# Decay masks moved from GpSimd products into the exponents by matmuls, in the gated DeltaNet passes of a hybrid encoder block

## The diff under test

The mask products of GpSimd go. The matmul that makes an exponent gets a second one that accumulates onto it: a constant fp32r matrix (`never`, -32768 where the inclusive mask is zero) through a stationary identity (`to_bank`), 512 columns wide, so that the exponential gives the inclusive masked decay (`d_incl`). A third matmul, after that exponential, adds -32768 on the diagonal (`no_diagonal`), and a second exponential gives the strict one (`d_strict`); the key products wait for it, as they overwrite the banks. The constants are made once by VectorE. The sum of the two directions stays at the end of a pass, but its scaling, square, sum and epsilon (`squares_of_result`) move to the middle of the next pass, and the root, norm, transpose and gate of the result move later too; the query scale gets three buffers. In the last level of the inverse and in its start, the two directions are joined in one instruction for each half of the partitions (four instructions of 64x256 become two of 64x512). `residual(g, 1)` goes ahead of a column split, `add_power(h, 5)` ahead of `new_values(g, 3)` on VectorE, and `solved(g, 0)` ahead of `key_products(h)` on TensorE. GpSimd makes the gates of head h+1 once the first powers of head h are transposed.

```diff
@@ -178,6 +178,7 @@
         pwT = deltanet.take(2, TT, P)
+        no_diagonal = sb("no_diagonal", [P, P], F32R)
         pw_c = sb("pw_c", [P, 2, TT, HB])[:, :, :, :]
@@ -198,6 +199,10 @@
         sz = [in_xs.take(S), sz1]
+        to_bank = rounded("to_bank", MIXER_FLOATS + deltanet.at, P)
+        assert deltanet.at + 2 * P <= AT_KEPT and behind.at + P <= behind.floats
+        never = [rounded("never_fwd", MIXER_FLOATS + deltanet.at + P, P),
+                 rounded("never_bwd", MIXER_FLOATS + AT_KEPT + KD * S + behind.at, P)]
         whi = [rounded("whi0", at_whi, KD, P), sb("whi1", [P, KD, P], F32R)[:, :, :]]
@@ -206,7 +211,7 @@
         rt = sb("rt", [P, 2, TT])
-        rq = sb("rq", [P, 2, TT])
+        rq = sb("rq", [P, 3, TT])
         r2 = sb("r2", [P, TT])
@@ -578,21 +583,12 @@
                 if h:
-                    pool.wait_ge(s("masked"), 4 * h)
+                    pool.wait_ge(s("decay_ps"), 2 * h)
+                    pool.wait_ge(s("pw0_ps"), 2 * h)
                 for d, m in ((FWD, upper_incl), (BWD, lower_incl)):
...
                         .then_inc(s("gmask_ready"), 1)
-
-            def masks(h):
-                if h:
-                    pool.wait_ge(s("qkd_ready"), 2 * h)
-                for d, strict, incl in ((FWD, upper_strict, upper_incl), (BWD, lower_strict, lower_incl)):
-                    pool.wait_ge(s("decay_ready"), 2 * h + d + 1)
-                    pool.tensor_tensor(d_strict[:, d], decay[:, d], wide(strict[:, :].unsqueeze(1), [P, TT, P]),
-                                       ALU.mult).then_inc(s("masked"), 1)
-                    pool.tensor_tensor(d_incl[:, d], decay[:, d], wide(incl[:, :].unsqueeze(1), [P, TT, P]),
-                                       ALU.mult).then_inc(s("masked"), 1)
@@ -601,13 +597,12 @@
             gate_masks(0)
-            for h in range(BH):
-                masks(h)
-                if h < BH - 1:
-                    gate_masks(h + 1)
+            for h in range(1, BH):
+                gate_masks(h)
             pool.wait_ge(s("silu_qkv"), BH)
-            pool.wait_ge(s("masked"), 4 * BH)
+            pool.wait_ge(s("decay_ps"), 2 * BH)
+            pool.wait_ge(s("ss_ps"), BH)
             pool.iota(t_i, [[1, DW]], base=-(TT - 1) * P, channel_multiplier=-1).then_inc(s("pool_setup"), 1)
@@ -723,12 +718,12 @@
                         pe.wait_ge(s("raw_ready"), 3 * h)
+                        if h >= 4:
+                            pe.wait_ge(s("ybT_ready"), h - 3)
                     elif part == 1:
...
                     pe.wait_ge(s("raw_ready"), 3 * h + 1)
-                    if h >= 3:
-                        pe.wait_ge(s("ybT_ready"), h - 2)
                 project(part_of_head(h, part), part % 2, 12 * half, 12 * half + 12)
@@ -745,6 +740,7 @@
                             pe.wait_ge(s("raw_ready"), 3 * BH)
+                            pe.wait_ge(s("ybT_ready"), BH - 3)
                         elif part == 1:
@@ -807,11 +803,21 @@
                 pe.wait_ge(s("gmask_ready"), 2 * h + d + 1)
+                if h == 0 and d == FWD:
+                    pe.wait_ge(s("exponents_ready"), 4)
                 mm(bank(6 + d), (lower_strict if d == FWD else upper_strict)[:, :],
-                   gmask[:, d].rearrange("p t i -> p (t i)")).then_inc(s("decay_ps"), 1)
+                   gmask[:, d].rearrange("p t i -> p (t i)"), True, False)
+                mm(tiles_of(6 + d), to_bank, wide(never[d].unsqueeze(1), [P, TT, P]), False, True)\
+                    .then_inc(s("decay_ps"), 1)
+
+            def strict_decays(h):
+                for d in (FWD, BWD):
+                    pe.wait_ge(s("decay_ready"), 2 * h + d + 1)
+                    mm(tiles_of(6 + d), no_diagonal[:, :], wide(to_bank.unsqueeze(1), [P, TT, P]), False, True,
+                       skip_group_check=True).then_inc(s("strict_ps"), 1)
             def key_products(h):
-                pe.wait_ge(s("decay_ready"), 2 * h + 2)
+                pe.wait_ge(s("strict_ready"), 2 * h + 2)
                 qk = qkv[h % 2][:, 0:2, :].rearrange("p w (t i) -> p w t i", t=TT)
@@ -946,7 +952,7 @@
                     if g + 3 < BH:
-                        pe.wait_ge(s("raw_ready"), 3 * (g + 3) + 1)
+                        pe.wait_ge(s("raw_ready"), 3 * (g + 3) + 3)
                     else:
@@ -966,10 +972,11 @@
                 norms(h)
+                strict_decays(h)
                 keys_by_token(h)
+                if h:
+                    solved(g, 0)
                 key_products(h)
-                if h:
-                    solved(g, 0)
                 ahead_part(0, 0)
@@ -985,8 +992,6 @@
                 ahead_part(1, 1)
-                if h >= 2:
-                    result_to_features(h - 2, 0)
                 grow(h, 1)
@@ -1006,6 +1011,8 @@
                     from_state(g, 3)
+                if h >= 2:
+                    result_to_features(h - 2, 0)
                 proj_z(h, 1)
@@ -1347,9 +1354,16 @@
             def decays(h):
+                if h:
+                    se.wait_ge(s("qkd_ready"), 2 * h)
                 for d in (FWD, BWD):
                     se.wait_ge(s("decay_ps"), 2 * h + d + 1)
-                    A(decay[:, d].rearrange("p t i -> p (t i)"), bank(6 + d), ACT.Exp).then_inc(s("decay_ready"), 1)
+                    A(d_incl[:, d], tiles_of(6 + d), ACT.Exp).then_inc(s("decay_ready"), 1)
+
+            def strict_decays(h):
+                for d in (FWD, BWD):
+                    se.wait_ge(s("strict_ps"), 2 * h + d + 1)
+                    A(d_strict[:, d], tiles_of(6 + d), ACT.Exp).then_inc(s("strict_ready"), 1)
@@ -1398,12 +1412,11 @@
+                strict_decays(h)
                 se.wait_ge(s("k_tok_ps"), h + 1)
...
                 A(rt[:, :, :], ss[:, :, :], ACT.Sqrt).then_inc(s("rt_ready"), 1)
-                if h >= 2:
-                    root_of_result(h - 2)
                 ahead_part(0)
@@ -1416,6 +1429,8 @@
                 evac_powers(h, 3)
+                if h >= 2:
+                    root_of_result(h - 2)
                 ahead_part(2)
@@ -1682,6 +1697,11 @@
                 cols_to_lo_part(m)
+            V.tensor_copy(to_bank, ident[:, :]).then_inc(s("exponents_ready"), 1)
+            V.tensor_scalar(no_diagonal[:, :], ident[:, :], -32768.0, None, ALU.mult).then_inc(s("exponents_ready"), 1)
+            for d, m in ((FWD, upper_incl), (BWD, lower_incl)):
+                V.tensor_scalar(never[d], m[:, :], 32768.0, -32768.0, ALU.mult, ALU.add)\
+                    .then_inc(s("exponents_ready"), 1)
@@ -1788,9 +1808,9 @@
                     .then_inc(s("scalars_ready"), 1)
-                V.reciprocal(rq[:, b, :], rt[:, 0, :]).then_inc(s("scalars_ready"), 1)
+                V.reciprocal(rq[:, h % 3, :], rt[:, 0, :]).then_inc(s("scalars_ready"), 1)
                 dve.wait_ge(s("scalars_ready"), 8 * h + 7)
-                V.tensor_scalar(rq[:, b, :], rq[:, b, :], BDH ** -0.5, None, ALU.mult)\
+                V.tensor_scalar(rq[:, h % 3, :], rq[:, h % 3, :], BDH ** -0.5, None, ALU.mult)\
                     .then_inc(s("scalars_ready"), 1)
@@ -1798,24 +1818,23 @@
                 for d in (FWD, BWD):
-                    dve.wait_ge(s("masked"), 4 * h + 2 * d + 1)
+                    dve.wait_ge(s("strict_ready"), 2 * h + d + 1)
                     for t in range(TT):
...
                 for d in (FWD, BWD):
-                    dve.wait_ge(s("masked"), 4 * h + 2 * d + 2)
+                    dve.wait_ge(s("decay_ready"), 2 * h + d + 1)
                     V.tensor_tensor(qkd[h % 2][:, d], kq[:, :, 0, :], d_incl[:, d], ALU.mult)\
...
                 dve.wait_ge(s("pT_made"), 2 * h + 2)
-                for d in (FWD, BWD):
-                    for rows in HALVES:
-                        last = V.tensor_tensor(tT_c[rows, d], pwT[rows, d, :, rows],
-                                               wide(ident[rows, rows].unsqueeze(1), [HB, TT, HB]), ALU.add)
+                for rows in HALVES:
+                    last = V.tensor_tensor(tT_c[rows], pwT[rows, :, :, rows],
+                                           wide(ident[rows, rows].unsqueeze(1).unsqueeze(1), [HB, 2, TT, HB]), ALU.add)
                 last.then_inc(s("tT_ready"), 1)
@@ -1825,10 +1844,9 @@
                 else:
-                    for d in (FWD, BWD):
-                        for rows in HALVES:
-                            last = V.tensor_tensor(tT[h % 2][rows, d, :, rows], tT_c[rows, d],
-                                                   blocks_of(7, 256 * d)[rows], ALU.add)
+                    for rows in HALVES:
+                        last = V.tensor_tensor(tT[h % 2][rows, :, :, rows], tT_c[rows],
+                                               bank(7).rearrange("p (d t i) -> p d t i", d=2, t=TT)[rows], ALU.add)
                     last.then_inc(s("tT_ready"), 1)
@@ -1880,8 +1898,10 @@
                 V.tensor_tensor(yb, o_dir[:, FWD], o_dir[:, BWD], ALU.add).then_inc(s("tail"), 1)
+
```

(28 more changed lines are left out.)

## The computation

```python
def gated_delta_rule_chunked(q, k, v, g, beta):
    n = S // CHUNK
    ...
    gc = jnp.cumsum(chunks(g[..., None])[..., 0], axis=-1)
    incl = jnp.tril(jnp.ones((CHUNK, CHUNK), dtype=bool))
    strict = jnp.tril(jnp.ones((CHUNK, CHUNK), dtype=bool), -1)
    gdiff = gc[..., :, None] - gc[..., None, :]
    decay = jnp.where(incl, jnp.exp(jnp.where(incl, gdiff, 0.0)), 0.0)
    kb = kc * bc[..., None]
    a_mat = jnp.where(strict, jnp.einsum('bhnid,bhnjd->bhnij', kb, kc) * decay, 0.0)
    rhs = jnp.concatenate([vc * bc[..., None], kb * jnp.exp(gc)[..., None]], axis=-1)
    sol = lax.linalg.triangular_solve(a_mat, rhs, left_side=True, lower=True, unit_diagonal=True)
    qk = jnp.einsum('bhnid,bhnjd->bhnij', qc, kc) * decay
    ...
    def step(state, inp):
        u_i, w_i, qk_i, qd_i, kd_i, gl_i = inp
        v_new = u_i - jnp.einsum('bhcd,bhde->bhce', w_i, state)
        o_i = jnp.einsum('bhcd,bhde->bhce', qd_i, state) + jnp.einsum('bhij,bhje->bhie', qk_i, v_new)
        state = state * gl_i[..., None, None] + jnp.einsum('bhcd,bhce->bhde', kd_i, v_new)
        return state, o_i
    ...

def gated_deltanet_branch(qkv, z, a_f, a_b, b_f, b_b, conv_w, ...):
    qkv = jax.nn.silu(centred_depthwise_conv(qkv, conv_w))
    q, k, v = jnp.split(qkv, 3, axis=-1)          # 8 heads of 128
    q = l2_normalize(q.reshape(shp)) * (B_HEAD_DIM ** -0.5)
    k = l2_normalize(k.reshape(shp))
    ...
    o_f = gated_delta_rule_chunked(q, k, v, g_f, beta_f)
    o_b = flip(gated_delta_rule_chunked(flip(q), flip(k), flip(v), flip(g_b), flip(beta_b)))
    o = rms_norm(o_f + o_b, norm_w) * jax.nn.silu(z.reshape(shp).astype(jnp.float32))
    ...

def reference(x, ...):                            # x (1, 512, 1024)
    h = rms_norm(x, norm1_w)
    proj = h @ w_in
    y_a = dilated_attention_branch(qa, ka, va)
    y_b = gated_deltanet_branch(...)
    merged = sigmoid(gate_a) * (y_a @ w_branch_a) + sigmoid(gate_b) * (y_b @ w_branch_b)
    x = x + merged @ w_out
    x = x + moe_ffn(rms_norm(x, norm2_w), ...)    # top 4 of 32 experts
    return rms_norm(x, norm_f_w)
```

## Where the time went without the edit

| what | value |
|---|---|
| median of 3 runs | 2258.16 us (2256.45 to 2278.23) |
| the profiled execution's own time | 2256.55 us |
| span of its profile | 2254.7 us |
| granted TensorE clock, mean | 0.953 |
| TensorE busy | 2048.2 us (91%) |
| VectorE busy | 1661.7 us (74%) |
| ScalarE busy | 1192.3 us (53%) |
| GpSimd busy | 188.9 us (8%) |
| stretch 190.00 to 243.48 us, in one pass | TensorE 48.91, VectorE 33.00, ScalarE 18.72, GpSimd 0.00 us busy |
| stretch 247.80 to 258.00 us, start of the next pass | TensorE 8.08, VectorE 9.47, ScalarE 1.59, GpSimd 4.41 us busy |

### Profiler output for the unedited kernel

How to read it: one execution, slowest core, us unless ns; L and a number is a source line. 1 busy time by engine, 2 the same in 40 slices (tenths; PEclk the granted TensorE clock), 3 DMA queues, 4 the chain that set the end, 5 groups by cost and what they waited for, 6 DMA issues and landing times.

```text
span 2254.7 us, 32659 instructions
## 1 busy us (share of the span) xinstructions
PE 2048.2 (91%) x12909; PEld 1646.9 (73%) x12909; DVE 1661.7 (74%) x1744; ACT 1192.3 (53%) x1055; POOL 188.9 (8%) x223
## 2 busy tenths in 40 slices
PE   6898899998998999877999999999999999999980
PEld 5777777777665887755888787778787788787760
DVE  3666677767666333359888989888989898998974
ACT  4333333332344222325676777777777777777751
POOL 1111111110000000001010101000101001010002
PEclk8999999998999999878999999999999999999995
DMA  4111111110112235226999999999999999999965
GB/s 116 30 39 39 39 39 39 39 30 2 48 42 71 71 94 192 101 103 242 333 380 367 370 377 364 367 359 375 365 387 361 379 370 375 376 382 371 363 245 196
DMA packets 165073, 498.04 MB, mean 221 GB/s; under 512 B 11959, under 2 KB 85815, under 8 KB 132183
## 3 DMA queue, kind: packets, MB, share of 16 engines
q1 hardware_dynamic: 153463, 454.82, 55.6%
q0 software_dynamic: 6912, 25.17, 3.0%
q10 hardware_dynamic: 4608, 16.78, 1.8%
HBM read 475.76 MB, written 20.97 MB: 220 GB/s over the span
## 4 chain that ended last, share of the span: by engine, by line
PE 37%; DVE 27%; DMA 23%; ACT 7%; issue 6%; SPq 0%; DVEq 0%; POOL 0%; POOLq 0%; ACTq 0%
PE ps L675 35%; DMA arena<-in_w_gate_up_dram 15%; DVE w L2130 15%; DMA arena<-in_w_down_dram 7%; ACT w L1547 6%; DVE xs L2337 1%; DVE xgT L2222 1%; DVE arena L2209 1%; PE ps L1078 1%; DVE arena L1830 1%; DVE cols_lo L1680 1%; DVE actT L2226 0%; DVE arena L1803 0%; DVE arena L2240 0%; DVE arena L1731 0%
## 5 line engine op out<-in xcount | busy, mean ns | idle before, releaser
L2130 DVE TENSOR_TENSOR w<-arena,w 128x2048 fp32r<-128x2048 f32 x384 | 869.8, 2285 | 136.0 <-ACT w L1547 135.1
L1547 ACT ACTIVATE w<-arena 128x2048 fp32r<-128x2048 f32 x384 | 734.3, 1917 | 338.2 <-DMA arena<-in_w_gate_up_dram 216.9
L675 PE MATMUL ps<-w,xgT 128*128 128x512 f32 x3072 | 724.7, 394 | 2.0 <-DVE w L2130 1.9
L675 PEld LDWEIGHTS ps<-w,xgT 128*128 128x128 f32 x3072 | 573.2, 189 | 142.0 <-issue 17.0
L675 PE MATMUL ps<-w,actT 128*128 128x512 f32 x1536 | 366.7, 396 | 26.3 <-DVE w L2130 11.4
L675 PEld LDWEIGHTS ps<-w,actT 128*128 128x128 f32 x1536 | 287.2, 190 | 93.7 <-DVE w L2130 20.2
L616 POOL TENSOR_TENSOR waited<-ones 128x1 f32<-128x1 f32 x65 | 49.9, 768 | 1489.2 <-PE ps L1179 1012.3
L675 PE MATMUL ps<-hT_hi,cols_lo 128*128 128x512 f32 x480 | 140.4, 393 | 0.0
L675 PE MATMUL ps<-arena 64*64 64x64 f32 (+4 forms) x1056 | 120.3, 286 | 2.0 <-DVE arena L2018 1.1
L1369 ACT ACTIVATE pw_c<-ps 128x512 f32<-128x512 f32 x40 | 23.9, 597 | 154.7 <-PE ps L675 154.7
L675 PE MATMUL ps<-hT_hi,whi 128*128 128x512 f32 x352 | 102.6, 432 | 1.9 <-ACT whi L1290 1.9
(11 more groups left out here) (290 smaller groups left out, 2347.3 us busy)
## 6 DMA issues: line engine op xcount, KB each, us to landing
arena<-in_w_gate_up_dram SPq DMA_DIRECT2D x256, 1024.0 KB, 7.1
arena<-in_w_down_dram SPq DMA_DIRECT2D x128, 1024.0 KB, 7.0
arena<-in_w_in_dram SPq DMA_DIRECT2D x60, 512.0 KB, 5.4
expert_rows<-arena ACTq DMA_DIRECT2D x32, 512.0 KB, 8.4
xs<-in_x_dram SPq DMA_DIRECT2D x8, 512.0 KB, 5.1
arena<-in_w_branch_b_dram SPq DMA_DIRECT2D x8, 512.0 KB, 6.1
arena<-in_w_out_dram SPq DMA_DIRECT2D x2, 2048.0 KB, 7.8
arena<-in_w_branch_a_dram SPq DMA_DIRECT2D x8, 256.0 KB, 5.6
```

The source lines that it names most:

```text
L675: return nc.tensor.matmul(o, lhsT, rhs, start=start, stop=stop, **kw)
L1547: A(w_hl[b][0], w_raw[b], ACT.Copy).then_inc(s(f"hi_ready{b}"), 1)
L2130: V.tensor_tensor(w_hl[b][1], w_raw[b], w_hl[b][0].bitcast(F32), ALU.subtract)\
```

## Timing with the edit

The kernel now needs 1.5% less time.

The kernel after takes 2232.61 us, the median of 4 runs (2231.78 to 2233.57). The runs of the kernel before beside them have a median of 2266.80 us (2256.45 to 2278.23). The ratio is 0.9852, with a 95% interval of 0.9813 to 0.9890: faster by 1.5%. The profiled execution took 2232.14 us itself.

A forecast was written before the change was run, and what follows sets the result against it. TensorE was taken to bound the DeltaNet passes. Waits of 31 us back, less 8.5 us for matmuls and about 1 us for constants, net 21 us; less 4 us, 17 us: 2241 us, range 2227 to 2256 us.

The forecast's parts named there:

- The wait at the pass end: TensorE's wait for the inverse's last level, about 2.07 us; 1.8 us back in each of 8 passes, 14 us.
- The residual: TensorE's mid-pass wait of 1.9 us for the residual from VectorE; 0.8 us back in 7 passes, 5 us.
- The wait at the pass start: TensorE's 1.82 us wait for VectorE's new values; 1.8 plus some 0.2 us back in 6 passes, 12 us; least sure.
- The price: Four more matmuls of 512 columns a pass on TensorE, 0.26 us each: 1.06 us a pass, 8.5 us in all.
- The 1 us for the constants: A cost of about 1 us for the constants, counted beside the added matmuls.
- The way to a slower kernel that the prediction named: TensorE waits some 2 us a pass for the strict exponential, GpSimd's gates delay the residual 1 us: about 2265 us.
- The 4 us taken off for waits that turn up elsewhere: Part of a removed wait usually shows up at the next dependence; 4 us off the net 21 us, leaving 17 us.
- a gain of under 1%: Whole kernel: a time within 1% of before had chance 0.61, faster by over 1% had 0.32.

## Review

### Why the prediction was right on the direction and the range, and where its sum was mis-sized

The main cause of the gain is the end of the pass. The last addition of the inverse now comes ahead of the new values of the last scan step on VectorE, in two instructions instead of four, and TensorE's wait for it went from 2.32 us in each pass but the first to nothing in most, 16 us in sum. With this part alone the kernel took 2238.89 us against 2265.89 us before (ratio 0.9826 to 0.9920); with this part alone undone in the kernel after it took 2258.52 us, a ratio to the kernel before of 0.9979 (0.9948 to 1.0011). The part that the change is named for, the masks by matmul, costs: with the masks put back on GpSimd a pass took 55.53 us, with them in the matmuls 56.86 us.

In passes at the full clock, the steps add up so (each from the trace of a kernel; 61.42 us is the kernel before with its end wait filled by matmuls whose result nobody reads, which kept the clock at 1.00):

| kernel | pass, us | step |
|---|---|---|
| before, at the full clock | 61.42 | |
| end part alone | 59.09 | -2.33 |
| plus residual and first solve ahead, norm and gate of the result later | 57.97 | -1.12 |
| plus squares moved to mid-pass | 55.53 | -2.44 |
| plus masks by matmul (the kernel after) | 56.86 | +1.33 |

Five passes are of this kind, which gives 23 us, and the half-clock stretches of the kernel before add 4.9 us: less the 0.5 us by which the first two stretches got longer, together the 27 us by which the way from the first Silu to the last got shorter.

The steps of the prediction, which summed waits to 31 us, took off 8.5 us for matmuls, 1 us for constants and 4 us for gains that would turn up as new waits, and said 2241 us:

- **The wait at the pass end, 14 us (1.8 us in 8 passes).** The mechanism was right, and as a wait the term was a little small. The estimate took 2.07 us a time, the mean of one wait of 0.76 us in the first pass and five of 2.32 us; all seven passes behind the first have 2.32 us. In sum 17.0 us of wait became 1.0 us. The whole part was worth more: 27 us between the medians when added to the kernel before (18 to 39 us by its interval), 25.9 us when taken out of the kernel after. Some 10 us of that are no wait for this addition. The clock accounts for part of them: the kernel after with the part undone has 4.6 us of half-clock cost between the first and the last Silu, and behind the last Silu the part was worth about 6 us (97.2 against 90.9 us, and 100.4 against 94.3 us), of which 3.8 us are waits. That the clock is all of the rest is not shown, but the runs agree with it: the granted clock of a whole run was 0.951 in the median of the runs before and 0.954 with this part alone, and 0.003 of 2260 us is some 7 us (an estimate).
- **The residual, 5 us (0.8 us in 7 passes).** Right in kind, but too small: seven waits went from 1.91 to 0.78 us, 7.9 us in sum. GpSimd's gates now run beside this stretch, but they lengthened the column split behind the residual (1.22 to 1.62 us) and not the residual itself (0.60 us).
- **The wait at the pass start, 12 us (2 us in 6 passes).** The wait went, as said, and the size was right: at the full clock the wait was 1.50 us in five passes and 0.65 us in a sixth, and moving the squares away from it shortened a pass by 2.44 us, 12 us in five. That the trace of the kernel before listed it only twice was a sign of something that the prediction noted and did not pursue: in three other passes TensorE ran at the half clock just ahead of it, so that it arrived late and found its data ready. There, twelve matmuls of 128x256 and 128x128 took 3.95 us, and 2.34 us in the passes at the full clock. The prediction also took GpSimd's products and the squares together as the cause, and that is right in a stricter sense: either one taken out of that stretch is enough. With the squares there and no mask products a pass took 56.88 us, the same as after; with the products there and no squares there was no wait either; with both the wait came back, 1.50 us a pass.
- **The price, 8.5 us (1.06 us a pass).** Right in kind, a little small: 1.33 us a pass. TensorE's busy time grew by 1.13 us and its idle time by 0.2 us, with a new wait of 0.37 us for the strict exponential in it. The 1 us for the constants cannot be read from these runs: the first Silu came at 66.12 us after and 65.26 us before, but at 67.03 us in a kernel without the constants. The way to a slower kernel that the prediction named, 2 us of that wait a pass, came to a fifth of it.
- **The 4 us taken off for waits that turn up elsewhere.** In the passes nothing of the kind turned up, as the residual's own remainder was in its term already. In the last scan 2.6 us did, and the prediction had not named the place: VectorE now scales and squares the result of the seventh head just ahead of the first residual there, and TensorE's wait for that residual grew from 1.63 to 4.24 us. With the squares put back at the end of the pass it was 1.63 us again, and that stretch took 90.0 us instead of 94.3 us, which is as much as the two kernels' medians differ by (2228.34 and 2232.61 us).
- **The clock: no term at all.** This is the step that was missing, and one reason why a gain of under 1% had the larger chance where 1.5% came; the other is that the end waits and the residual gave 24 us and not 19 us. The trace of the kernel before showed a granted clock of 0.95 to 0.97 in its passes, half the full one (1.2 of 2.4 GHz) in stretches of some 3 to 4 us between a pass end and the first squarings of the next. Filling the end wait with seven matmuls that nobody reads raised it to 1.00 in these five passes and made the kernel faster (ratio 0.9932 to 0.9992), with all the other waits left. How much of the time is at the half clock varies from run to run: of 13 runs of the kernel before, those above 2265 us had a granted clock of 0.948 to 0.951, those below 2263 us one of 0.952 or 0.953. The kernel before ran from 2249 to 2278 us, the one after within 1.8 us. Against the 2258 us from which the prediction started the gain is 26 us, against the median of the runs beside the kernel after it is 34 us. So it is in part luck that the time fell into the range of 2227 to 2256 us: the range was wide enough for a gain that the sum had no term for.

The Trainium skill, in "TensorE: Matmul & The Clock Gate", section "What's actually happening", says that a gate sets the clock by how busy TensorE has been, at one of two levels. These traces agree on the two levels: the granted clock was 1.00 or 0.50 in nearly every microsecond of the passes. They agree on the cause only in part: the filled wait kept the clock up, but with the end part alone the stretches stayed, and with the masks put back two passes had one with no wait above 0.8 us. Those two began right behind sixteen matmuls of one column; others, in the kernel with the end part alone, began right behind the wait of 1.9 us for the residual. What draws the clock down beside the waits was not isolated, and stays open.

The Trainium skill, in "SBUF — State Buffer", section "Who interferes with whom", says that VectorE and GpSimd contend for a shared port pair, which is an exclusive lock, and that an instruction of VectorE with two SBUF inputs contends with one of GpSimd that reads SBUF. This case agrees that they hold each other up: a 128x512 square took 1.64 to 1.65 us beside a mask product and 0.69 us without. It cost time only because the next thing on VectorE was what TensorE waited for.

Not settled is what the whole kernel would gain by dropping the mask part: the medians say 8.5 us, but stretches behind the passes with the same code differed by 5 us or more between the profiled executions (the attention 149.7 or 151.9 us, the experts' gate and up matmuls 1176.2 to 1186.9 us from first to last).

### What to carry to other kernels

Look first for the wait that comes last in each pass and for what stands ahead of it in the producer's order: moving one addition ahead of two small operations that were not urgent, and whose input VectorE had to wait for, brought most of this change's gain, while the large rebuild of the masks cost time. Read the granted clock pass by pass, and if a known wait is missing from some passes, look for a slow stretch ahead of it that hides it; removing one of the two alone may then bring nothing. Two engines that slow each other down matter only in the stretch that someone waits for, and it is enough to move either of them out of it. Work that is moved from the end of a pass into the middle of the next has no next pass behind the last one: look at where it lands there.

### What the runs showed of the hardware that I had not expected

Seven matmuls whose result nobody reads, put into a wait, made the kernel 0.1 to 0.7% faster, and its runs lay within 8 us where those of the kernel before went over 25 us. And a half-clock stretch can be free: with it and without it a pass took 61.40 and 61.42 us, as the slow matmuls only used up a wait of 1.5 us that would have followed.
